# Hybrid decoder step: weights earlier in the load order, first unit in two token parts, and three reorderings

## The chip, the cores and the metric

The kernel runs on one core of a Trainium2 chip. The metric is the time of one execution in microseconds (us) of the device; the number that counts is the median of several executions. The kernel before has a median of 1019.15 us over three executions (1018.39 to 1019.32).

## The reference

One inference step of a one-layer decoder trunk, in float32. 512 prompt tokens and 8 x 4 sample tokens (544 in all, width 1024) share all weights. What matters here, cut down:

```
h = rmsnorm(x, norm_mix)
xr, gr, q, k, v, iq, ik, iw, ga, gb = split(h @ w_in)
A = (rg_lru(conv4(xr)) * gelu(gr)) @ w_rnn_out
sel = top_k(sum_h w[h] * relu(iq[h] . ik[s]))     # the indexer, causal
B = softmax(q.k[sel] + bias) . v[sel] @ w_att_out # per head
x += (sigmoid(ga)*A + sigmoid(gb)*B) @ w_o
x += (silu(rmsnorm(x) @ w_gate) * (rmsnorm(x) @ w_up)) @ w_down
x += sigmoid(rmsnorm(x) @ w_ple_gate) * (p @ w_ple_proj)
y = rmsnorm(x, norm_final)
```

The outputs are y, the new keys, values and index keys, and the recurrent states, for both groups of tokens.

## The kernel before

**Numbers.** Every float32 operand of a large product is split into a rounded high part and the remainder, the low part. A product is made of three: high weights by high operand, high by low, low by high. All tokens lie on the columns (544, as two halves of 272), the model's width on 8 chunks of 128 partitions.

**Units.** The weights are cut into units of 8 chunks of 128 x 128 (512 KB), numbered in the order of their use, in a ring of four buffers. SP loads a unit (`load`), ScalarE rounds it (`round_weights`), GpSimd subtracts (`lower_weights`), TensorE multiplies (`run`): 48 products of 272 columns. The semaphores `w_hi`, `w_lo`, `w_used` count units. Units 0 to 3 are the index queries, unit 4 the index keys, then q, k, v and the rest; 0 to 4 use the raw, not yet normalized tokens, with the norm's gain multiplied into the weights. For units 0 and 1 ScalarE and VectorE make high and low weights chunk by chunk (`gained_hi`, line 678, `gained_lo`, line 1218; `w_first` counts the first seven chunks of unit 0). For units 2 to 4 GpSimd multiplies by the gain first (`gained_weights`, line 1799).

**The start.** SP issues, in order, the gain, the sample tokens, four tiles of 128 prompt tokens, units 0 and 1, small parameters, units 2 and 3, and later the pages of the cache's index keys. TensorE turns the token tiles (`raw_turn`, line 1979), in the order of `raw_jobs`: a prompt tile in two jobs of four 128 x 128 blocks, the sample tokens in one job of eight small ones. ScalarE rounds what was turned (`raw_hi`, line 673), VectorE subtracts (`raw_lo`, line 1206). In between stand products of ones (`warm`, line 2063), which write a bank that nobody reads. After the last turns `run(0)` and `run(1)` follow. In unit 1, ahead of chunk 6, TensorE waits for the scaled diagonals (`s_diag`) and spreads the tokens' factors over all partitions (line 2094); VectorE copies them (line 1268) and scales unit 0's result by them (`scaled_queries`, line 1229).

**The factors.** ScalarE squares the token tiles with a sum (line 689). VectorE makes mean and inverse (lines 1194, 1195), ScalarE the root (`start_root`, line 664), VectorE five diagonals (line 1265). On VectorE the mean stands behind the copies of the turned tokens 1, 2 and 3 (`raw_copy`, line 1210); GpSimd adds up tile 0 and the sample tokens (`raw_sum`, line 1805).

**The attention's end.** Heads and blocks of the prompt's attention are 32 steps, laced between the units of the merge gates. For a step TensorE turns the probabilities, ScalarE copies them out (`attend_turned`, line 963), TensorE multiplies with the values (line 2354). ScalarE also makes the tanh of the gate units (`gate_tanh`, line 988). Each engine's order is written out by hand; nothing is planned at run time.

Of the kernel before, what the change touches and what calls it, by code (L numbers as in the profile page):

```python
# [10 lines left out]
ALU = mybir.AluOpType  # L11
# [159 lines left out]
def hybrid_decoder_step(nc, a, o):  # L171
# [131 lines left out]
    with ctx:  # L303
# [67 lines left out]
        def bank(job):  # L371
            return psX[AUX[job] % 2]
# [29 lines left out]
        def got_tile(eng, t, it=0):  # L402
            eng.wait_ge(w_used, LAST_UNIT[t] + 1 + 4 * it)
# [34 lines left out]
        def gain_rows(cols):  # L438
# [4 lines left out]
        U["pp2"] = FIRST[("pp", DC // 2)]  # L443

        h_last = (0, U["wo"], FIRST[("down", 0, True)])
        raw_jobs = [(0, 0), (0, 1), (TT, 0), (1, 0), (1, 1), (2, 0), (2, 1), (3, 0), (3, 1)]
        raw_bank = {(0, 0): psX[0], (0, 1): psX[1], (TT, 0): psD[:, 0, :], (1, 0): psD[:, 2, :], (1, 1): psD[:, 3, :],
                    (2, 0): held[:, 0, :], (2, 1): held[:, 1, :],
                    (3, 0): bank(("h", 3, 0)), (3, 1): bank(("h", 3, 1))}

        def columns(t):

# [16 lines left out]
        def _(sp):  # L469
            def load(n, it=0):  # L470

                _, _, (w, r0, rc, c0, cc, _, _) = UNITS[n]
                if n >= RING:
                    sp.wait_ge(w_lo, n - RING + 1 + 4 * it)
                columns = slice(c0, c0 + cc) if isinstance(it, int) else bass.ds(c0 + 2 * P * it, cc)
                src = a[w][0, P * r0:P * (r0 + rc), columns].rearrange("(c p) n -> p c n", p=P)
                sp.dma_start(wraw[:, n % RING, 0:rc, 0:cc], src).then_inc(w_loaded[n % RING], 16)
# [8 lines left out]
            sp.dma_start(gain8[:], a["norm_mix"][0].rearrange("(c p) -> c p", p=P)).then_inc(gain_in, 16)  # L486
            sp.dma_start(xtok[0:NS, TT, :], a["x_sample"].rearrange("b j d -> (b j) d")).then_inc(x_in[TT], 16)
            for t in range(TT):
                sp.dma_start(xtok[:, t, :], a["x_prompt"][0, P * t:P * (t + 1), :]).then_inc(x_in[t], 16)
            load(0)  # L490
            load(1)
            for row, name in ((R_MIX, "norm_mix"), (R_FFN, "norm_ffn"), (R_PLE, "norm_ple"), (R_CB, "conv_b"),
                              (R_BA, "b_rg_a"), (R_BX, "b_rg_x"), (R_LAM, "lru_lambda")):
# [146 lines left out]
        def _(act):  # L640
# [61 lines left out]
            sc.activation(stat[:, 32:33], stat[:, 33:34], ACT.Sqrt)  # L702
            start_square(TT)
            start_square(0)
            for t, k in raw_jobs[:-1]:
                raw_hi(t, k)
            act.wait_ge(gain_ok, 1)
            gained_hi(0, 0)
            raw_hi(TT - 1, 1)
            for c in range(1, DC):  # L710
                gained_hi(0, c)
            for c in range(DC):
                gained_hi(1, c)
            start_square(1)
            start_square(2)
            start_square(3)
            round_weights(2)
            start_root()
            round_weights(3)

            def decay_start():
# [300 lines left out]

            for i in range(2 * DC):
                kind, j, _ = TILES[FIRST_TILE["gb"] + i]
                if kind == "gb":
                    gate_tanh(DC + j, FIRST_TILE["gb"] + i)
                if i == 0:
                    attend(STEPS - 1)
                    attend(STEPS)
                elif i == 1:  # L1030
                    attend(STEPS + 1)
                    attend(STEPS + 2)
                round_weights(n + RING)
# [148 lines left out]
        def _(dve):  # L1182
# [33 lines left out]
            def gained_lo(n, c):  # L1216
                dve.wait_ge(gw_hi, DC * n + c + 1)
                ins = v.scalar_tensor_tensor(wlo[:, n, c, :], wraw[:, n, c, :], gainT[:, c:c + 1],  # L1218
                                             whi[:, n, c, :].bitcast(F32), ALU.mult, ALU.subtract)
                if c == DC - 1:  # L1220
                    ins.then_inc(w_lo, 1)
                elif n == 0:
                    ins.then_inc(w_first, 1)

            def scaled_queries(j):

                t = NTH[("iq", j, False)]
                got_tile(dve, t)
                read_tile(v.tensor_tensor(two(iqT[:, j, :]), two(rb[:]), acc(t), ALU.mult), t)

            def normal_rows(c):
# [10 lines left out]
                v.tensor_tensor(h_lo[:, c, :], hmul[c % 2][:], h_hi[:, c, :].bitcast(F32), ALU.subtract)\  # L1242
                    .then_inc(hn_lo, 1)

            for t, k in raw_jobs[:-1]:
                raw_lo(t, k)
            dve.wait_ge(gain_ok, 1)
            gained_lo(0, 0)
            raw_lo(TT - 1, 1)
            for c in range(1, DC):  # L1250
                gained_lo(0, c)
            raw_copy(1, 0)
            raw_copy(1, 1)
            for c in range(DC):
# [529 lines left out]
        def _(pool):  # L1784
# [65 lines left out]
            link(g_.memset(mask0[:], 0.0))  # L1850
            link(causal(mask0[:], OFF))
            pool.wait_ge(gain_ok, 1)
            raw_sum(0)
            raw_sum(TT)
            gained_weights(2)
            gained_weights(3)
            pool.wait_ge(w_lo, 2)
            lower_weights(2)
            lower_weights(3)
            gained_weights(RING)  # L1860
# [103 lines left out]
        def _(pe):  # L1964
# [16 lines left out]
            operands = {"r": (r_hi, r_lo), "h": (h_hi, h_lo), "y": (act_hi, act_lo), "m": (act_hi, act_lo), "f": (act_hi, act_lo),  # L1981
                        "p": (p_hi, p_lo)}

            def wait_operand(n, c):

                kind = TILES[UNITS[n][0]][0]
                firsts = (FIRST[("gate", 0)], U["pg"])
                if n == 0:
                    if c % 4 == 0:
                        pe.wait_ge(r_ok, raw_jobs.index((TT - 1, c // 4)) + 1)  # L1990
                    if c < DC - 1:
                        pe.wait_ge(w_first, c + 1)
                    else:
                        pe.wait_ge(w_lo, 1)
                elif n == U["q"]:
                    pe.wait_ge(hn_lo, c + 1)
                elif n in firsts:
                    pe.wait_ge(g_lo, DC * firsts.index(n) + c + 1)
                elif n == FIRST[("rnn", 0)]:
                    pe.wait_ge(y_lo, c + 1)  # L2000
                elif n == FIRST[("att", 0)]:
                    pe.wait_ge(o_lo, c + 1)
                    job_read(pe, "so")
                elif n == U["wo"]:
                    pe.wait_ge(m_lo, c + 1)
                elif n == U["pp"]:
                    job_read(pe, ("p", TT - 1))
                    job_read(pe, ("p", TT))
                elif n in (FIRST[("down", 0, False)], FIRST[("down", 0, False)] + 1):
                    pe.wait_ge(f_lo, c + 1)  # L2010
                elif n in (FIRST[("down", 0, True)], FIRST[("down", 0, True)] + 1):
                    pe.wait_ge(f_lo, FA + c + 1)

            def run(n, it=0, begin=0, end=UC):

                t, part, (_, _, rc, _, cc, operand, k0) = UNITS[n]
                parts = len(TILES[t][2])
                s = n % RING
                if begin == 0:
                    if part == 0 and t >= 2:  # L2020
                        pe.wait_ge(tile_read[t % 2], t // 2 + 2 * it)
                    if not (isinstance(it, int) and n == 0):
                        pe.wait_ge(w_lo, n + 1 + 4 * it)
                b0 = 2 * (t % 2)
                if operand == "o":
                    hi, lo = act_hi[:, 8:FA, :], act_lo[:, 8:FA, :]
                else:
                    hi, lo = operands[operand][0][:], operands[operand][1][:]
                for c in range(begin, min(rc, end)):
                    wait_operand(n, k0 + c)  # L2030
                    for w, m in ((whi, hi), (whi, lo), (wlo, hi)):
                        for half in range(2):
                            ins = te.matmul(psD[0:cc, b0 + half, 0:HT], w[:, s, c, 0:cc],  # L2033
                                            m[:, k0 + c, HT * half:HT * (half + 1)],
                                            start=(part == 0 and c == 0 and w is whi and m is hi),
                                            stop=(part == parts - 1 and c == rc - 1 and w is wlo))
                if end >= rc:
                    ins.then_inc(w_used, 1)
# [21 lines left out]
            def warm(times, blocks=2):  # L2060

                for _ in range(times):
                    te.matmul(psD[:, 1, 0:blocks * P], ones[:], ones[:].unsqueeze(1).broadcast_to([P, blocks, P]),
                              start=True, stop=True)

            def token_turn(kind, src, t):
# [10 lines left out]
            pe.wait_ge(ident_ok, 1)  # L2077
            pe.wait_ge(gain_in, 16)
            turn(psD[:, 2, 0:DC], gain8[:]).then_inc(gain_col, 1)
            warm(3)  # L2080
            for t, k in raw_jobs:
                raw_turn(t, k)
                if k or t == TT:
                    warm(1, 1)
            warm(2)
            run(0)
            pe.wait_ge(x_ok_v, 2)
            run(1, end=6)
            pe.wait_ge(x_ok_v, 4)
# [447 lines left out]
```

## Time and profile before

| | |
|---|---|
| median of three executions | 1019.15 us |
| the profiled execution | 1013.91 us |
| its span | 1012.2 us |
| busy: TensorE, VectorE, ScalarE, GpSimd | 998.1, 518.3, 423.1, 448.7 us |
| the same as shares of the span | 99%, 51%, 42%, 44% |
| TensorE's granted clock, mean of the span | 0.997 |
| DMA | 101.98 MB, mean 101 GB/s |

The span runs from the first to the last instruction of the program; the execution's time holds a little more. A busy TensorE means that products are in flight, not that they are at their peak. Where TensorE is busy 99% of the time, its few gaps, and the stretches at a lower clock, are what other engines and the transfers can still cost; the busy shares of the others say little.

### The profile page before, as it was taken

How to read it: one execution, taken by the hardware profiler on the slowest of the kernel's cores; microseconds unless marked ns; L12 is line 12 of the kernel's file. 1: busy time of each engine (PE TensorE's matmuls, PEld its weight loads, DVE VectorE, ACT ScalarE, POOL GpSimd, SP SyncE). 2: the span in 40 equal slices, each digit the busy share in tenths (PEclk: the TensorE clock that was granted, in tenths of full speed). 3: DMA queues.
4: the chain of work that ended last, by engine and by line, in shares of the span. 5: the costliest groups of instructions: out<-in, count | busy, mean ns of one | idle time of the engine just before them, and what ended most of it. 6: DMA issues, size and time to landing. Idle time of an engine off the chain costs nothing.

```text
span 1012.2 us, 19324 instructions
## 1 busy us (share of the span) xinstructions
PE 998.1 (99%) x7838; PEld 956.9 (95%) x7838; DVE 518.3 (51%) x812; ACT 423.1 (42%) x722; POOL 448.7 (44%) x301
## 2 busy tenths in 40 slices
PE   8999999999999999999999999999999999999997
PEld 7977997899998899899999999999999999999997
DVE  6758897688984343333564233332001333334565
ACT  6443244889974344333245222322112222233545
POOL 4532531386795454343444443343343344244440
PEclk9999999999999999999999999999999999999999
DMA  7653376532234215053434322322333222222502
GB/s 204 207 114 100 89 216 182 147 92 66 82 84 111 57 49 125 2 136 96 141 94 131 99 84 83 95 67 79 88 111 105 84 83 67 66 79 60 165 4 89
DMA packets 168767, 101.98 MB, mean 101 GB/s; under 512 B 12634, under 2 KB 160770, under 8 KB 168434
## 3 DMA queue, kind: packets, MB, share of 16 engines
q1 hardware_dynamic: 168690, 100.91, 35.1%
q8 instruction: 54, 0.88, 0.4%
q14 instruction: 23, 0.19, 0.1%
HBM read 93.26 MB, written 7.63 MB: 100 GB/s over the span
## 4 chain that ended last, share of the span: by engine, by line
PE 94%; DVE 2%; DMA 2%; ACT 1%; issue 1%; SPq 0%; DVEq 0%; ACTq 0%
PE psD L2033 84%; PE psX L2259 1%; PE psX L1979 1%; PE psX L2330 1%; PE held L1979 1%; PE held L2354 1%; PE psX L2145 1%; PE psD L2464 1%; DMA wraw<-in_w_in 1%; DMA x<-x_saved 1%; DVE wlo L1218 1%; PE held L2215 0%; PE held L2273 0%; DVE act_lo L1571 0%; DMA kpg<-in_cache_k 0%
## 5 line engine op out<-in xcount | busy, mean ns | idle before, releaser
L1818 POOL TENSOR_TENSOR wlo<-wraw,whi 128x1024 fp32r<-128x1024 f32 (+3 forms) x211 | 384.7, 1835 | 474.3 <-ACT whi L661 472.9
L2033 PE MATMUL psD<-h_hi,whi 128*128 128x272 f32 x1504 | 319.5, 294 | 0.0
L2033 PE MATMUL psD<-h_hi,wlo 128*128 128x272 f32 x1504 | 311.1, 288 | 0.0
L2033 PE MATMUL psD<-h_lo,whi 128*128 128x272 f32 x1504 | 310.4, 288 | 0.0
L661 ACT CAST whi<-wraw 128x1024 fp32r<-128x1024 f32 (+4 forms) x163 | 152.8, 938 | 236.4 <-PE psD L2033 219.0
L2033 PEld LDWEIGHTS psD<-h_hi,whi 128*128 128x128 f32 x1504 | 236.6, 188 | 11.5 <-issue 9.6
L2033 PEld LDWEIGHTS psD<-h_lo,whi 128*128 128x128 f32 x1504 | 236.3, 188 | 0.0
L2033 PEld LDWEIGHTS psD<-h_hi,wlo 128*128 128x128 f32 x1504 | 235.1, 189 | 0.0
L2033 PE MATMUL psD<-act_hi,whi 128*128 128x272 f32 x672 | 140.6, 290 | 0.7 <-DVE act_lo L1571 0.5
L2033 PE MATMUL psD<-act_hi,wlo 128*128 128x272 f32 x672 | 139.1, 288 | 0.0
L2033 PE MATMUL psD<-act_lo,whi 128*128 128x272 f32 x672 | 138.6, 288 | 0.0
L2033 PEld LDWEIGHTS psD<-act_hi,whi 128*128 128x128 f32 x672 | 105.6, 189 | 1.3 <-DVE act_lo L1571 0.7
L2033 PEld LDWEIGHTS psD<-act_lo,whi 128*128 128x128 f32 x672 | 105.6, 188 | 0.0
L2033 PEld LDWEIGHTS psD<-act_hi,wlo 128*128 128x128 f32 x672 | 105.0, 189 | 0.0
L1686 DVE TENSOR_TENSOR x<-x,psD 128x544 f32<-128x544 f32 x16 | 11.5, 721 | 99.5 <-PE psD L2033 99.5
L1086 ACT ACTIVATE sg<-sg 128x544 f32<-128x544 f32 x22 | 14.5, 659 | 111.1 <-DVE sg L1637 111.1
L1665 DVE TENSOR_TENSOR hmul<-sg,psD 128x544 f32<-128x544 f32 x22 | 15.9, 721 | 85.2 <-PE psD L2033 85.2
L1668 DVE TENSOR_TENSOR act_lo<-hmul,act_hi 128x544 f32 (+1 forms) x20 | 44.7, 2233 | 18.5 <-ACT act_hi L1011 18.5
L1637 DVE TENSOR_TENSOR sg<-rb,psD 128x544 f32<-128x544 f32 x28 | 20.2, 721 | 62.4 <-PE psD L2033 62.4
L1518 DVE CUSTOM_DVE_ANT_0 pr<-psX,tm 128x128 f32<-128x128 f32 (+3 forms) x32 | 15.5, 486 | 53.3 <-PE psX L2330 53.0
L1910 POOL TENSOR_TENSOR tm<-th,score 128x256 f32<-128x256 f32 (+2 forms) x24 | 24.5, 1026 | 26.0 <-DVE stat L1518 26.0
L963 ACT COPY pT<-held 128x128 f32<-128x128 f32 (+3 forms) x32 | 13.6, 424 | 45.5 <-PE held L1979 45.4
(307 smaller groups left out, 1139.2 us busy)
## 6 DMA issues: line engine op xcount, KB each, us to landing
wraw<-in_w_in SPq DMA_DIRECT2D x48, 512.0 KB, 4.5
wraw<-in_w_ffn_gate SPq DMA_DIRECT2D x22, 512.0 KB, 3.8
wraw<-in_w_ffn_up SPq DMA_DIRECT2D x22, 512.0 KB, 3.8
wraw<-in_w_ffn_down SPq DMA_DIRECT2D x16, 384.0 KB, 3.3
wraw<-in_w_ffn_down SPq DMA_DIRECT2D x16, 320.0 KB, 3.1
kpg<-in_cache_k SPq DMA_DIRECT2D x16, 256.0 KB, 3.0
wraw<-in_w_rnn_out SPq DMA_DIRECT2D x8, 512.0 KB, 4.6
wraw<-in_w_o SPq DMA_DIRECT2D x8, 512.0 KB, 6.4
```

The lines of the kernel that those rows point to most:

```text
L661: sc.copy(whi[:, n % RING, 0:rc, 0:cc], wraw[:, n % RING, 0:rc, 0:cc]).then_inc(w_hi, 1)
L963: sc.copy(pT[s % 2][:, 0:block_of(s) + 1, :].rearrange("p k t -> p (k t)"), psX[2][:, 0:w])\
L1086: sc.activation(sg[k % 2][:], sg[k % 2][:], ACT.Silu).then_inc(act_ok, 1)
L1518: read_job(v.tensor_tensor_reduce(pr[st % 3][:, 0:w], bank(("qk", st))[:, 0:w], tm[st % 2][:, 0:w], -1.0, 3.0e38, ALU.add, ALU.min, stat[: ...
L1637: read_tile(v.tensor_tensor(two(sg[k % 2][:]), two(rb[:]), acc(t), ALU.mult), t)
L1665: read_tile(v.tensor_tensor(two(hmul[k % 2][:]), two(sg[k % 2][:]), acc(t), ALU.mult), t)
L1668: v.tensor_tensor(chunk(act_lo, f - 1), hmul[(k - 1) % 2][:], chunk(act_hi, f - 1).bitcast(F32), ALU.subtract).then_inc(f_lo, 1)
L1686: read_tile(v.tensor_tensor(two(x[:, j, :]), two(x[:, j, :]), acc(t), ALU.add), t)
L1818: ins = g_.tensor_tensor(wlo[:, s, r0:r1, 0:cc], wraw[:, s, r0:r1, 0:cc], whi[:, s, r0:r1, 0:cc].bitcast(F32), ALU.subtract)
L1910: g_.tensor_tensor(tm[s % 2][:, 0:w], th[h % 2][:, SEQ - w:SEQ], m[:], ALU.add).then_inc(tm_ok, 1)
L1979: return te.transpose(out, src, ident[0:rows, 0:rows])
L2033: ins = te.matmul(psD[0:cc, b0 + half, 0:HT], w[:, s, c, 0:cc], m[:, k0 + c, HT * half:HT * (half + 1)], start=(part == 0 and c == 0 and w ...
```

## The change

- `raw_jobs`: the sample tokens' turns come after tile 1; their bank in PSUM is another, and so is that of the warming products.
- SP issues unit 0 ahead of token tile 2.
- ScalarE and VectorE round and subtract the first five jobs, then all of unit 0's weights, then the other four jobs.
- TensorE runs unit 0 in two parts: tokens 0 to 255, with the turns of tiles 2 and 3 ahead of chunks 3 and 6, then tokens 256 to 543. Some warming products go.
- Unit 1's products wait for each chunk of weights, not for all eight.
- Unit 0's result is read in two operations.
- ScalarE's root comes ahead of the rounding of unit 2.
- GpSimd's token sums wait for unit 0's low weights, and its multiplies of units 2 and 3 for unit 1's.
- At the attention's end ScalarE makes the last step's copy ahead of a gate's tanh.

```diff
-        raw_jobs = [(0, 0), (0, 1), (TT, 0), (1, 0), (1, 1), (2, 0), (2, 1), (3, 0), (3, 1)]
+        raw_jobs = [(0, 0), (0, 1), (1, 0), (1, 1), (TT, 0), (2, 0), (2, 1), (3, 0), (3, 1)]
+        first_cut = 2 * P
@@ SP
             for t in range(TT):
+                if t == 2:
+                    load(0)
                 sp.dma_start(xtok[:, t, :], ...).then_inc(x_in[t], 16)
-            load(0)
             load(1)
@@ ScalarE
-            for t, k in raw_jobs[:-1]:
+            for t, k in raw_jobs[:5]:
                 raw_hi(t, k)
             act.wait_ge(gain_ok, 1)
-            gained_hi(0, 0)
-            raw_hi(TT - 1, 1)
-            for c in range(1, DC):
+            for c in range(DC):
                 gained_hi(0, c)
+            for t, k in raw_jobs[5:]:
+                raw_hi(t, k)
...
             start_square(3)
+            start_root()
             round_weights(2)
-            start_root()
             round_weights(3)
...
+                if i == 1:
+                    attend(STEPS + 1)
                 if kind == "gb":
                     gate_tanh(DC + j, FIRST_TILE["gb"] + i)
...
                 elif i == 1:
-                    attend(STEPS + 1)
                     attend(STEPS + 2)
@@ VectorE (the order of raw_lo and gained_lo changes as on ScalarE)
-                if c == DC - 1:
-                    ins.then_inc(w_lo, 1)
-                elif n == 0:
-                    ins.then_inc(w_first, 1)
+                ins.then_inc(w_lo if c == DC - 1 else w_first, 1)
...
+                if j == 0:
+                    v.tensor_tensor(iqT[:, 0, 0:first_cut], rb[:, 0:first_cut], psD[:, 0, 0:first_cut], ALU.mult)
+                    read_tile(v.tensor_tensor(iqT[:, 0, first_cut:T], rb[:, first_cut:T], psD[:, 1, 0:T - first_cut],
+                                              ALU.mult), t)
+                    return
@@ GpSimd
             pool.wait_ge(gain_ok, 1)
+            pool.wait_ge(w_lo, 1)
             raw_sum(0)
             raw_sum(TT)
+            pool.wait_ge(w_lo, 2)
             gained_weights(2)
             gained_weights(3)
-            pool.wait_ge(w_lo, 2)
             lower_weights(2)
@@ TensorE
+                elif n == 1:
+                    pe.wait_ge(*((w_first, DC + c) if c < DC - 1 else (w_lo, 2)))
...
-            warm(3)
-            for t, k in raw_jobs:
+            warm(2)
+            for t, k in raw_jobs[:5]:
                 raw_turn(t, k)
-                if k or t == TT:
+                if k:
                     warm(1, 1)
-            warm(2)
-            run(0)
+            for part, (c0, c1) in enumerate(((0, first_cut), (first_cut, T))):
+                for c in range(DC):
+                    if part == 0 and c in (3, 6):
+                        raw_turn(2 + c // 6, 0)
+                        raw_turn(2 + c // 6, 1)
+                    wait_operand(0, c, part)
+                    for w, m in ((whi, r_hi), (whi, r_lo), (wlo, r_hi)):
+                        ins = te.matmul(psD[:, part, 0:c1 - c0], w[:, 0, c, :], m[:, c, c0:c1],
+                                        start=(c == 0 and w is whi and m is r_hi), stop=(c == DC - 1 and w is wlo))
+            ins.then_inc(w_used, 1)
             pe.wait_ge(x_ok_v, 2)
             run(1, end=6)
```

## Rows read from the trace of the kernel before

**Rows 1.** Stretches: us, busy time of each engine, granted clock, DMA share, GB/s.

```profile
19.90:22.50 2.60, 0.00 (x0) 0.00 (x1) 2.60 (x6) 2.12 (x4) 1.33 (x2) 1.00 0.11 25
22.50:28.70 6.20, 6.17 (x37) 6.20 (x38) 3.58 (x11) 1.14 (x2) 4.70 (x3) 0.72 0.55 137
428.00:440.00 12.00, 10.81 (x94) 10.53 (x94) 2.13 (x3) 3.66 (x7) 3.69 (x2) 1.00 0.72 199
```

**Rows 2.** The chain that ended last, first 60 us: start, us, what.

```profile
3.53 8.76 DMA wraw<-in_w_in
...
17.00 5.39 DVE wlo L1218 x8
...
22.53 6.28 PE psD L2033 x36
28.81 1.45 PE held L2094 x12
...
32.59 18.18 PE psD L2033 x144
```

**Rows 3.** DMA issues of the second, then the third prompt tile; last, us to landing.

```profile
xtok<-in_x_prompt SPq DMA_DIRECT2D x1, 512.0 KB, 5.7
...
xtok<-in_x_prompt SPq DMA_DIRECT2D x1, 512.0 KB, 6.6
```

**Rows 4.** Timeline of the first 21 us: start, us, engine, line, operation.

```profile
1.65 1.84 SPq L489 DMA_DIRECT2D xtok<-in_x_prompt  x4
...
7.68 0.68 PE L1979 MATMUL psD<-ident,xtok 32*128 32x32 f32 x8
...
8.61 1.04 PE L1979 MATMUL psD<-ident,xtok 128*128 128x128 f32 x8
...
13.14 4.50 ACT L678 ACTIVATE whi<-wraw,gainT 128x128 fp32r<-128x128 f32 x15
...
13.89 1.92 DVE L1218 SCALAR_TENSOR_TENSOR wlo<-wraw,gainT,whi 128x128 fp32r<-128x128 f32 x7
...
15.72 1.28 DVE L1210 COPY x<-psD 128x512 f32<-128x512 f32 x2
...
20.99 0.19 ACT L689 ACTIVATION_READ_ACCUMULATOR junk<-xtok 128x1 f32 x1
```

**Rows 5.** Timeline near 17 us, GpSimd's multiplies and one subtraction of VectorE.

```profile
17.19 4.00 POOL L1799 TENSOR_TENSOR wraw<-wraw,gainT 128x1024 f32<-128x1024 f32 x2 [4.92 <-DMA wraw<-in_w_in]
...
17.44 1.99 DVE L1218 SCALAR_TENSOR_TENSOR wlo<-wraw,gainT,whi 128x128 fp32r<-128x128 f32 x1
```

**Rows 6.** Timeline from 22 to 26.4 us, the way to the diagonals.

```profile
22.46 2.39 POOL L1818 TENSOR_TENSOR wlo<-wraw,whi 128x1024 fp32r<-128x1024 f32 x1 [1.27 <-DVE wlo L1218]
...
24.70 0.17 DVE L1194 TENSOR_SCALAR stat<-stat 128x5 f32<-128x5 f32 x1
...
25.25 1.03 ACT L661 CAST whi<-wraw 128x1024 fp32r<-128x1024 f32 x1
25.37 1.01 DVE L1265 TENSOR_SCALAR diag<-ident,stat 128x128 f32<-128x128 f32 x5 [0.28 <-ACT stat L664]
```

**Rows 7.** Timeline near 300 us, a scalar operation of VectorE beside GpSimd.

```profile
299.94 2.38 POOL L1818 TENSOR_TENSOR wlo<-wraw,whi 128x1024 fp32r<-128x1024 f32 x1
...
300.13 2.28 DVE L1526 TENSOR_SCALAR pr<-pr,stat 128x128 f32<-128x128 f32 x1
```

**Rows 8.** The chain's last part: products of 256 and 288 columns.

```profile
988.34 8.86 PE psD L2464 x72
```

**Rows 9.** Timeline of the attention's end.

```profile
426.00 0.60 PE L1979 MATMUL held<-ident,pr 128*128 128x128 f32 x4
...
428.15 0.62 ACT L988 ACTIVATE sg<-psD 128x544 f32<-128x544 f32 x1 [2.34 <-PE psD L2033]
428.67 0.58 ACT L963 COPY pT<-held 128x512 f32<-128x512 f32 x1
429.30 1.09 PE L2354 MATMUL held<-pT,vtok 128*64 128x128 f32 x16 [1.19 <-ACT pT L963]
```

More of the change, by code:

```diff
@@ L445, in hybrid_decoder_step @@
         h_last = (0, U["wo"], FIRST[("down", 0, True)])
-        raw_jobs = [(0, 0), (0, 1), (TT, 0), (1, 0), (1, 1), (2, 0), (2, 1), (3, 0), (3, 1)]
-        raw_bank = {(0, 0): psX[0], (0, 1): psX[1], (TT, 0): psD[:, 0, :], (1, 0): psD[:, 2, :], (1, 1): psD[:, 3, :],
+        raw_jobs = [(0, 0), (0, 1), (1, 0), (1, 1), (TT, 0), (2, 0), (2, 1), (3, 0), (3, 1)]
+        raw_bank = {(0, 0): psX[0], (0, 1): psX[1], (TT, 0): psD[:, 1, :], (1, 0): psD[:, 2, :], (1, 1): psD[:, 3, :],
                     (2, 0): held[:, 0, :], (2, 1): held[:, 1, :],
                     (3, 0): bank(("h", 3, 0)), (3, 1): bank(("h", 3, 1))}
+        first_cut = 2 * P
         def columns(t):
@@ L1243, in normal_lo @@
                     .then_inc(hn_lo, 1)
-            for t, k in raw_jobs[:-1]:
+            for t, k in raw_jobs[:5]:
                 raw_lo(t, k)
             dve.wait_ge(gain_ok, 1)
-            gained_lo(0, 0)
-            raw_lo(TT - 1, 1)
-            for c in range(1, DC):
+            for c in range(DC):
                 gained_lo(0, c)
+            for t, k in raw_jobs[5:]:
+                raw_lo(t, k)
             raw_copy(1, 0)
@@ L1982, in _, with wait_operand @@
                         "p": (p_hi, p_lo)}
-            def wait_operand(n, c):
+            def wait_operand(n, c, part=0):
                 kind = TILES[UNITS[n][0]][0]
@@ L1989, in wait_operand @@
                     if c % 4 == 0:
[L1990 to L1994, printed above, removed]
+                        pe.wait_ge(r_ok, raw_jobs.index((TT - 1 if part else 1, c // 4)) + 1)
+                    if part == 0:
+                        pe.wait_ge(*((w_first, c + 1) if c < DC - 1 else (w_lo, 1)))
+                elif n == 1:
+                    pe.wait_ge(*((w_first, DC + c) if c < DC - 1 else (w_lo, 2)))
                 elif n == U["q"]:
@@ L2021, in run @@
                         pe.wait_ge(tile_read[t % 2], t // 2 + 2 * it)
-                    if not (isinstance(it, int) and n == 0):
+                    if not (isinstance(it, int) and n <= 1):
                         pe.wait_ge(w_lo, n + 1 + 4 * it)
@@ L2062, in warm @@
                 for _ in range(times):
-                    te.matmul(psD[:, 1, 0:blocks * P], ones[:], ones[:].unsqueeze(1).broadcast_to([P, blocks, P]),
+                    te.matmul(psD[:, 0, 0:blocks * P], ones[:], ones[:].unsqueeze(1).broadcast_to([P, blocks, P]),
                               start=True, stop=True)
@@ L2079, in _ @@
             turn(psD[:, 2, 0:DC], gain8[:]).then_inc(gain_col, 1)
-            warm(3)
-            for t, k in raw_jobs:
+            warm(2)
+            for t, k in raw_jobs[:5]:
                 raw_turn(t, k)
-                if k or t == TT:
+                if k:
                     warm(1, 1)
-            warm(2)
-            run(0)
+            for part, (c0, c1) in enumerate(((0, first_cut), (first_cut, T))):
+                for c in range(DC):
+                    if part == 0 and c in (3, 6):
[6 more added lines that the diff above has]
+            ins.then_inc(w_used, 1)
             pe.wait_ge(x_ok_v, 2)
```

## The prediction

> **What bounds the kernel now.** I read the page's first part: TensorE is the engine that is busy nearly all the span, so a change pays only where TensorE waits, or where its clock is low. The chain of waits says where that is: in the first 60 us it runs over a DMA, then over VectorE, and over TensorE alone from 22.53 us [rows 2]. The reader is to see three things. The first weight tile lands at 3.53 + 8.76 = 12.29 us. Eight subtractions of the second unit (line 1218) take 5.39 us and end at 22.39. The 36 products behind them take 6.28 us, while 144 later ones take 18.18, or 0.126 us each; 36 should take 4.5. The stretches show why: TensorE is idle from 19.9 to 22.5, and from 22.5 to 28.7 its mean granted clock is 0.72 [rows 1], which, between the levels of 2.4 and 1.2 GHz, is 56% of 6.2 us, 3.5 us, at the low one. So the clock's fall costs 6.28 - 4.5 = 1.75 us. From 28.81 on TensorE works without a gap worth naming until the attention's end; there it waits 1.19 us for a copy on ScalarE [rows 9].
>
> **The change part by part**, in the profiled execution's own time (span 1012.2 us, execution 1013.91). The three runs shown have a median of 1019.15, 5.24 us above it; I take that difference as unchanged.
>
> *First weights third.* Four token tiles are issued 0.46 us apart from 1.65 [rows 4]; the second lands at 2.11 + 5.7 = 7.8, the third at 2.57 + 6.6 = 9.2 [rows 3]. The weights now have the third place. Their landing is bounded by 9.2, and by today's 12.29. I take 9.2 to 9.7, near the row of that place. Token tiles 2 and 3 move back one place, to at most 12.3, the place that the weights had; they are used at 12.3 and 14.4 (below). SP issues the same transfers, and what stands behind the second weights keeps its place.
>
> *The first unit.* The second token tile's eight turns take 1.04 us, the sample tokens' eight 0.68 [rows 4]. From 7.9, with one warm product between, TensorE is done at 9.9. ScalarE then casts and is free for the weights at 10.3, after they have landed. One chunk costs it 0.40 us, with a new one each (4.50 - 0.40)/14 = 0.29; VectorE's subtraction 0.35, each (1.92 - 0.35)/6 = 0.26 [rows 4]. So chunk 0 is at TensorE at 11.2, chunk 7 ready at 13.1. Products of 256 and 288 columns take 8.86/72 = 0.123 us [rows 8], so the split into 24 + 24 costs nothing beside 48 of 0.126. The last four groups of turns move inside, 0.52 each: six chunks and three groups end at 11.2 + 2.2 + 1.56 = 15.0, the fourth at 15.5, the first part at 16.2. Tile 3's cast and subtraction need about 0.6 each: 16.3 and 16.9. Part two starts at 16.4 and ends at 16.4 + 24 x 0.128 = 19.5.
>
> *The second unit.* ScalarE is past the last cast at 16.0 and weighs in eight more chunks until 18.3. VectorE makes the two copies (1.28 for two, 0.60 apart [rows 4]) from 16.9 to 18.1 and then the eight subtractions. Today two of these are stretched to the length of a GpSimd multiply, 1.99 for 0.35 while GpSimd runs 4.00 us [rows 5]; GpSimd now waits until they are done, so they take 7 x 0.26 + 0.35 = 2.2 and end at 20.2, call it A (22.39 today). TensorE now takes them chunk by chunk: the first is there at 18.5, so at 19.5 nothing holds it, and six chunks end at 19.5 + 4.5 = 24.1. That is where today's 28.81 stands.
>
> *What is late next.* Then TensorE needs the scaled diagonals (line 2094). VectorE's four copies run from A to 22.6; the squares on ScalarE, 3.6 us that ended at 21.18 [rows 4], end at 18.3 + 3.6 = 22.0. At 22.6 comes the small mean (line 1194). But GpSimd, held back until A, now multiplies units 2 and 3 from 20.3 to 24.3 (4.00 [rows 5]). A scalar operation of VectorE from SBUF to SBUF can be held for a whole GpSimd instruction: at 300.13 one of 128 columns took 2.28 us and ended at 302.41, where GpSimd ended at 302.32 [rows 7]. Whether one of five elements is held, the row does not tell: at 24.70 it took 0.17 and ended at 24.87, GpSimd at 24.85 [rows 6]. Bounds: ends at 22.8, or at 24.3. I take 24.3, after the held kin. The Trainium skill, "VectorE: DVE Perf Modes", What auto-detection actually checks, says a single-source operation with both ends in SBUF takes both ports if its outermost sizes are even or equal; five to five is equal, so by that rule it is held. By it the sum below stands; without it the slow rival's.
>
> From there the order of today repeats: today mean at 24.70, cast of unit 2 at 25.25, five diagonals from 25.37 for 1.01 [rows 6]. The root now stands ahead of the cast, which thus starts at 24.7 and ends at 25.7; GpSimd, which needs the cast, is idle in between and the diagonals run free, 24.8 to 25.8. TensorE starts them at 25.9 after 1.8 us of waiting, 2.9 earlier than 28.81. What follows is today's (two chunks, the parameter turns), and unit 2's low weights are there at 25.8 + 2.39 = 28.2 [rows 6], before 29.6, when TensorE asks. The first query tile is read by two operations in place of one; the extra one costs at most a copy, 0.7 us, ends before 29.6, and is bounded below by nothing.
>
> *Clock.* 2.6 us idle was followed by the low clock, 1.19 us at 429 was not [rows 1, 9]. For 1.8 us the bounds are 0 and 1.75; the nearer row is 1.19, so I take 0. The warm products that are dropped cost 0 for the same reason; the thinner work before 11.2 is the same unknown.
>
> *The attention's end.* Today ScalarE sits until 428.15 for the next tile's tanh and copies the last block only at 428.67, though its turns ended at 426.60; TensorE waits 1.19 and starts at 429.30 [rows 9]. Ahead of the tanh the copy runs 426.7 to 427.3, so the products start at 428.1: 1.2 gained. The tanh starts no later. Behind it stand the output copy, which waits for the products, and the next cast; both come earlier.
>
> *Carried through.* Units 2 on are bound by TensorE (144 products without a break [rows 2]), and SP's page loads keep their own pace. Sum: 2.9 - 0.1 for TensorE's start + 1.2 = 4.0. 1013.91 - 4.0 = 1009.9; on the median 1019.15 - 4.0 = **1015.1**, 0.39% faster.
>
> **The rivals.**
>
> *Diagonals held one by one (slower).* If the mean is not held, it ends at 22.8, the root lets the cast run 23.1 to 24.1, and GpSimd goes on at 24.3 without a gap. The five diagonals start at 23.2 and are of the kind that is held [rows 7]; one passes after each GpSimd instruction. GpSimd still has two subtractions of 2.39 [rows 6] and one multiply of about half a 2.0, so the last passes near 24.3 + 2 x 2.39 + 1.1 + 0.5 = 30.7. TensorE starts them at 30.8, 2.0 later than today, after 6.7 us idle, so the clock falls as today, 1.75, now behind line 2094 and not before it. Net 2.0 + 1.75 - 1.2 = 2.6 slower: 1021.7. It decides if the cast ends before GpSimd's second multiply, 0.2 us apart in my sum. For it: the operation's 0.17 shows no stretch of its own. Against: the held kin. Chance 0.15.
>
> *The clock falls once more.* The 1.8 us wait or the thin start brings the low clock: 1.75 back, 1016.8. For it: the fall after 2.6. Against: none after 1.19. Chance 0.25.
>
> *No wait at all.* If neither mean nor diagonals are held, they are ready at 23.2 + 1.0 = 24.2 and TensorE goes on at 24.3: 4.5 - 0.1 + 1.2 = 5.6 gained, 1013.5. Against it stand [rows 7]. Chance 0.08.
>
> *The early weights are not early.* If they land as late as 12.29, or a token tile ends last, 2.0 of the startup's gain goes and the wait at the diagonals moves with it: 1019.15 - 2.0 = 1017.2, and 1018 if later units then wait for GpSimd, which starts units 2 and 3 later than its 17.19 [rows 5] in any case. For it: the transfers overlap, the second lands 5.7 us behind its issue [rows 3]. Against: the third place landed at 9.2. Chance 0.12.
>
> **How the numbers follow.** The forecast has 0.40, with its own range 1014.2 to 1016.0. Below it lies the case at 1013.5, above it 1016.8, 1017 to 1018 and 1021.7. The range 1013.0 to 1019.0 leaves out the slow rival and tails. A measurement of this kernel can tell about 0.2%, 2.0 us, from no change: faster is below 1017.1, slower above 1021.2. Faster: 0.40 + 0.08 + most of 0.25, less tails: 0.68. Slower: most of 0.15: 0.12. Within: 0.20.
>
> **What would show it.** First high weights on ScalarE near 10.3 and the first product near 11.2 (first part late: the landing was wrong). Subtractions of unit 2 at 0.35 each, none at 1.99. Line 1194 long, ending with GpSimd's second multiply, and a TensorE gap near 24 us of about 1.8; if line 1194 is 0.17 long and the line 1265 operations are 2 us each, the slow rival holds. The granted clock after that gap. At about 425 no wait of line 2354 for the copy. The prediction is wrong if line 2094 starts after 27.5 or unit 2 waits for its low weights.

## The result, and the profile after

| | before | after |
|---|---|---|
| median, us | 1018.41 | 1010.41 |
| lowest to highest | 1012.37 to 1019.36 (12 runs) | 1009.09 to 1014.85 (12 runs) |
| profiled execution, its span | 1013.91, 1012.2 | 1012.17, 1010.5 |

The ratio after to before is 0.9944, interval 0.9924 to 0.9964: faster, where 1015.1 was forecast, in a range of 1013.0 to 1019.0. The time lies 2.6 us below the range. The ratio of the two medians is lower still, 0.992. They differ because the times of the kernel before fall into two groups, 1012.4 to 1013.1 and 1018.1 to 1019.4, and a median falls into the one or the other. That is the first thing the forecast had not taken in; the experiments below are about it.

The chain that ended last, of the kernel after: start, us, what.

```profile
17.25 2.10 DVE wlo L1222 x8
...
21.74 1.48 DVE stat L1198
...
23.70 1.02 DVE diag L1271 x5
...
24.86 1.69 PE held L2109 x12
26.55 2.73 PE psD L2040 x12
...
30.29 19.72 PE psD L2040 x144
```

The eight subtractions of unit 1 take 2.10 us in place of 5.39 [rows 2]. The small mean, 0.17 before [rows 6], takes 1.48. The scaled diagonals (line 2109, before 2094) start at 24.86 in place of 28.81 [rows 2].

The timeline of the kernel after: first the start of unit 0, then the mean between GpSimd's second multiply and its first subtraction.

```profile
9.22 2.45 ACT L681 ACTIVATE whi<-wraw,gainT 128x128 fp32r<-128x128 f32 x8
...
10.43 0.35 PE L2099 MATMUL psD<-r_hi,whi 128*128 128x256 f32 x1 [1.51 <-DVE wlo L1222]
...
21.28 1.90 POOL L1805 TENSOR_TENSOR wraw<-wraw,gainT 128x1024 f32<-128x1024 f32 x1
21.66 1.55 DVE L1198 TENSOR_SCALAR stat<-stat 128x5 f32<-128x5 f32 x1
...
24.68 2.36 POOL L1824 TENSOR_TENSOR wlo<-wraw,whi 128x1024 fp32r<-128x1024 f32 x1 [1.50 <-ACT whi L664]
```

The mean ends where the second multiply ends, at 23.2. The five diagonals (line 1271, 23.70 to 24.72) stand in the pause of 1.50 us in which GpSimd waits for the cast behind the root.

Stretches of the kernel after, columns as in [rows 1].

```profile
23.40:24.86 1.46, 0.09 (x1) 0.03 (x1) 1.04 (x6) 1.40 (x3) 0.18 (x1) 1.00 0.20 45
...
26.85:30.29 3.44, 3.44 (x21) 3.11 (x19) 3.38 (x6) 1.30 (x2) 3.44 (x3) 0.50 0.53 137
30.29:33.67 3.38, 3.38 (x16) 3.38 (x16) 3.28 (x5) 2.70 (x5) 0.19 (x1) 0.50 0.21 48
```

TensorE waits 1.37 us for the diagonals, and in this execution its clock is at the lower level, 1.2 GHz, from 26.85 to 33.67. In the five of the 12 runs with a mean clock of 0.999 or more the time is 1009.1 to 1009.8; the other seven lie at 1010.3 to 1014.9.

The chain at the attention's end, kernel after: the products with the values follow with no wait, 427.46 in place of 429.30 [rows 9].

```profile
425.95 1.51 PE psD L2040 x12
427.46 1.02 PE held L2369 x16
```

### The profile page after: what moved, and what is told of

It is laid out like the page before. It is cut to its first block, busy times and chain, and to the rows that moved or that the text cites. A ratio compares the mean times of both kernels' runs of the same rounds, so it can differ in the third digit from the quotient of the medians.

```text
span 1010.5 us, 19302 instructions
## 1 busy us (share of the span) xinstructions
PE 997.3 (99%) x7826; PEld 956.1 (95%) x7826; DVE 518.6 (51%) x813; ACT 423.2 (42%) x722; POOL 447.2 (44%) x301
## 4 chain that ended last, share of the span: by engine, by line
PE 94%; DVE 2%; DMA 1%; ACT 1%; issue 0%; SPq 0%; DVEq 0%; ACTq 0%
PE psD L2040 83%; PE psX L1986 2%; PE psX L2274 1%; PE held L1986 1%; PE psX L2345 1%; PE held L2369 1%; PE psX L2160 1%; PE psD L2479 1%; DMA x<-x_saved 1%; DMA xtok<-in_x_prompt 0%; PE held L2230 0%; PE held L2288 0%; DVE x L1214 0%; DVE act_lo L1577 0%; DMA kpg<-in_cache_k 0%
## 5 line engine op out<-in xcount | busy, mean ns | idle before, releaser
L1692 DVE TENSOR_TENSOR x<-x,psD 128x544 f32<-128x544 f32 x16 | 11.5, 721 | 99.5 <-PE psD L2040 99.5
L1643 DVE TENSOR_TENSOR sg<-rb,psD 128x544 f32<-128x544 f32 x28 | 20.2, 721 | 62.4 <-PE psD L2040 62.4
```

Source lines behind the costliest of these rows:

```text
L1643: read_tile(v.tensor_tensor(two(sg[k % 2][:]), two(rb[:]), acc(t), ALU.mult), t)
L1692: read_tile(v.tensor_tensor(two(x[:, j, :]), two(x[:, j, :]), acc(t), ALU.add), t)
```

## The experiments

Each kernel was timed beside the kernel before on the same chip; times are medians.

**What splits the times of the kernel before?** The first theory was TensorE's clock.

`e1`: the kernel before, unchanged.

> The kernel before, unchanged. Its twelve timed runs stand in two groups, 1012.4 to 1013.1 and 1018.1 to 1019.4, and the one whose trace was read is of the lower. Theory C (clock): the groups differ in TensorE's clock near the start alone, so in the upper group the mean granted clock is lower by about 5.5 x 2 / 1013 = 1.1 points of a hundred than in the lower one, and a trace of the upper group shows some 11 us more at the low level before 45 us. Rival D (elsewhere): the clock is the same in both groups, 0.997, and the 5.5 us stand in a wait further on.

`e2`: six products of ones in the kernel before, in TensorE's wait ahead of unit 1.

```diff
+            def fill(out, times):
+                for _ in range(times):
+                    te.matmul(out, ones[:], ones[:].unsqueeze(1).broadcast_to([P, 2, P]), start=True, stop=True)
...
             pe.wait_ge(x_ok_v, 2)
+            fill(psD[:, 2, 0:2 * P], 6)
             run(1, end=6)
```

> The kernel before with six products of ones (2.6 us) in TensorE's idle between the first and the second unit, into the bank that the second unit overwrites. Theory C: with the idle filled the clock does not fall, so all runs lie near 1013.9 - 1.75 = 1012 or below and the upper group at 1018 to 1019 is gone: 5 to 7 us under the kernel before by medians. Rival D: the upper group stays, 1017 to 1019, at most 1.75 below.

Measured: `e1` 1018.07 (1012.48 to 1019.58), the kernel before beside it 1014.24 (31 runs, of which 16 at 1011.9 to 1014.2 and 15 at 1016.7 to 1019.5). `e2` 1016.37 (1012.27 to 1019.95), ratio 1.0011 (0.9988 to 1.0034). The upper group stays, so the low clock behind the filled wait does not make it. Inside the lower group the clock does show: beside `e1`, the eight of its runs with a mean clock of 1.000 took 1011.9 to 1013.1 us, the eight at 0.997 or 0.998 took 1013.4 to 1014.2. The two profiles fell into different groups, and that points to the cause. `e1` (lower group, 1012.48), timeline, then chain:

```profile
17.00 2.08 POOL L1799 TENSOR_TENSOR wraw<-wraw,gainT 128x1024 f32<-128x1024 f32 x1 [4.66 <-DMA wraw<-in_w_in]
...
17.24 1.99 DVE L1218 SCALAR_TENSOR_TENSOR wlo<-wraw,gainT,whi 128x128 fp32r<-128x128 f32 x1
```

```profile
17.06 5.39 DVE wlo L1218 x8
...
22.59 4.75 PE psD L2033 x36
27.35 1.45 PE held L2094 x12
...
31.12 18.18 PE psD L2033 x144
```

`e2` (upper group), the same two views:

```profile
17.27 3.15 POOL L1799 TENSOR_TENSOR wraw<-wraw,gainT 128x1024 f32<-128x1024 f32 x1 [4.96 <-DMA wraw<-in_w_in]
...
17.79 0.34 DVE L1218 SCALAR_TENSOR_TENSOR wlo<-wraw,gainT,whi 128x128 fp32r<-128x128 f32 x1
```

```profile
16.56 2.10 DVE wlo L1218 x8
...
22.80 5.70 DVE diag L1265 x5
...
28.64 2.15 PE held L2100 x12
...
34.14 18.21 PE psD L2033 x144
```

In `e1` GpSimd's multiply and VectorE's first subtraction start together (17.00 and 16.98); the next subtraction is held, 1.99 for 0.34, the eight take 5.39, and everything behind them comes when GpSimd is idle. In `e2` the subtractions began 0.8 us before the weights landed. Now the multiply is the one held (3.15 for 1.90), and the eight take 2.10. But then mean and diagonals run while GpSimd is busy, and the five diagonals take 5.70 in place of 1.01. Unit 2 starts 3.0 us later. Theory E: which engine gets through first depends on how far the subtractions are when the weights of unit 2 land; nothing in the program fixes this order, and it makes the two groups.

The other three profiles in which the kernel before's order is open fit. The first subtraction began 0.27 us ahead of the multiply in the profiled execution before and at the same time in `e7`, both with 5.39 us for the eight; in `e4`, whose start is that of the kernel before, it began 0.91 us ahead. There the chain is that of the upper group:

```profile
16.89 2.10 DVE wlo L1219 x8
...
23.14 5.65 DVE diag L1266 x5
...
35.78 18.21 PE psD L2034 x144
```

**Testing theory E.** `e7`: the kernel before, with the root ahead of the cast. `e8`: the kernel before, with GpSimd's wait ahead of its multiplies. `e5`: the changed kernel, with the cast ahead of the root again.

```diff
# e7 (e5 is the same pair of lines, the other way round, in the changed kernel)
-            round_weights(2)
             start_root()
+            round_weights(2)
# e8
+            pool.wait_ge(w_lo, 2)
             gained_weights(2)
             gained_weights(3)
-            pool.wait_ge(w_lo, 2)
```

> The kernel before with one edit: the root is issued ahead of ScalarE's cast of unit 2. Theory E (order at 17 us): the before has two courses. If GpSimd's first multiply comes with VectorE's first unit-1 subtraction, the eight subtractions are stretched to 5.39 us and the diagonals run free later (1.01 us for five; 1012 to 1014). If the subtractions are under way first, they take 2.10, but then the five diagonals are held one by one behind GpSimd's subtractions (5.65 to 5.70 us; 1016.5 to 1019.5). With the root ahead of the cast GpSimd has no subtraction to run while the diagonals are made, so the second course must lose the held diagonals: five in about 1.0 us, ended near 23.8, and the scaled-diagonal products then start near 24.5 in place of 28.6 to 28.9. So E expects no run above 1015: runs of the first course stay at 1012 to 1014, runs of the second come to 1009 to 1011. Rival D2 (the upper group comes from elsewhere, a DMA or the clock for reasons of its own): the upper group at 1017 to 1019.5 stays in about half of the runs.

> The kernel before with one edit: GpSimd waits for the low weights of unit 1 ahead of its multiplies of units 2 and 3 and not behind them. Theory E: the eight subtractions are then never stretched (2.1 us), GpSimd multiplies from about 19 to 23 and subtracts right behind it until 27.6, so the diagonals are held one by one in every run: only the upper group is left, 1016.5 to 1019.5, and the lower one (1012 to 1014) is gone; in the profile five diagonals take 5.6 to 5.8 us and TensorE starts the scaled-diagonal products at 28.5 to 29.5. Rival D2: both groups stay, about half and half.

> The changed kernel with one edit undone: ScalarE's cast of unit 2 stands ahead of the root again. Theory E: GpSimd goes from its multiplies (19.4 to 23.2) to its subtractions without a pause, the five diagonals from 23.7 are held one by one, 5.7 us in place of 1.02, TensorE starts line 2109 near 29 in place of 24.86, and the clock falls behind the 5.5 us wait: 3.5 to 7 us above the changed kernel's 1009 to 1010.4, so 1013 to 1017, nearly all of the change's gain lost. Rival (the root's place is no matter, the gain comes from the early weights and the split first unit): within 1 us of the changed kernel.

Measured, the kernel before at 1018.09 (26 runs, 1012.5 to 1019.5):

- `e7` 1010.84: four runs at 1008.97 to 1009.40, four at 1012.29 to 1012.88, none above. Ratio 0.9936 (0.9912 to 0.9960). No run of the upper group is left, and half of the runs lie below the lower one, as E says. The profile is of the slower four, with the subtractions at 5.39; the others have no profile.
- `e8` 1018.81 (1017.22 to 1019.71), ten runs, all in the upper group.
- `e5` 1019.51 (1018.40 to 1022.12): one pair of lines costs the changed kernel all its gain and more. E had the direction and the mechanism, but it forecast 1013 to 1017.

The timeline of `e8` shows how diagonals are held, one behind each of three GpSimd instructions (the fourth and fifth run free):

```profile
22.90 2.37 POOL L1818 TENSOR_TENSOR wlo<-wraw,whi 128x1024 fp32r<-128x1024 f32 x1
25.23 2.34 POOL L1818 TENSOR_TENSOR wlo<-wraw,whi 128x1024 fp32r<-128x1024 f32 x1
27.52 1.15 POOL L1799 TENSOR_TENSOR wraw<-wraw,gainT 128x576 f32<-128x576 f32 x1
...
23.47 1.88 DVE L1265 TENSOR_SCALAR diag<-ident,stat 128x128 f32<-128x128 f32 x1 [0.27 <-ACT stat L664]
25.27 2.37 DVE L1265 TENSOR_SCALAR diag<-ident,stat 128x128 f32<-128x128 f32 x1
27.57 1.18 DVE L1265 TENSOR_SCALAR diag<-ident,stat 128x128 f32<-128x128 f32 x1
```

The chain of `e8` shows what that costs:

```profile
29.24 3.04 PE held L2094 x12
...
35.66 18.21 PE psD L2033 x144
```

Of the 4.5 us by which unit 2 starts later than in `e1` (35.66 for 31.12), 1.9 is the later start of the products with the diagonals (29.24 for 27.35). The other 2.6 is TensorE's clock, 0.50 from 28.9 to 34 us, behind a wait of 4.9 us: these twelve products take 3.04 for 1.45. So the clock is more than half of the difference between the two profiles, but it follows from the held diagonals. The profiled execution is the fastest of the ten; what the others, at a mean clock of 0.992 to 0.996, add to it was not profiled.

And in `e5` the chain and one stretch show why it is dearer than forecast: behind 6.0 us of idle TensorE the low clock lasts 11.5 us and more.

```profile
24.05 5.62 DVE diag L1271 x5
...
29.80 3.03 PE held L2109 x12
...
36.87 20.21 PE psD L2040 x144
```

```profile
29.80:41.30 11.50, 11.50 (x52) 10.88 (x53) 7.86 (x13) 5.11 (x9) 0.45 (x1) 0.50 0.46 108
```

**Which parts of the change pay?** `e10`: the edits of `e7` and `e8` together, in the kernel before: no early weights, no split unit, the attention as it was. `e6`: the changed kernel without GpSimd's wait. `e4`: the kernel before, with the attention's edit alone.

```diff
# e6
-            pool.wait_ge(w_lo, 2)
             gained_weights(2)
             gained_weights(3)
+            pool.wait_ge(w_lo, 2)
# e4
+                if i == 1:
+                    attend(STEPS + 1)
...
                 elif i == 1:
-                    attend(STEPS + 1)
```

> The kernel before with two edits alone: the root ahead of ScalarE's cast of unit 2, and GpSimd's wait for the low weights of unit 1 ahead of its multiplies. The weights, the first unit and the attention stay as before. Theory E: neither of the two courses is left. The subtractions take 2.1 us (17.0 to 19.1), GpSimd multiplies from 19.2 to 22.9, the mean is held until 22.9, the diagonals run free until 24.5, and the scaled-diagonal products start near 24.6, the time at which the unit's products end: all runs between 1008.9 and 1010, none at 1012 to 1013 and none above, so the whole gain of the change without its early weights, split unit and attention. Rival F (the early weights and the split first unit make a good part of the gain): 1011 to 1013.

> The changed kernel without GpSimd's wait for the low weights of unit 1 ahead of its multiplies of units 2 and 3. Theory E: the order at 17 us is open again. Where the multiply comes first the eight subtractions take about 5.4 us, TensorE waits for them inside unit 1 and line 2109 starts 2 to 3 us later: 1011.5 to 1013.5. Where the subtractions come first it is as the changed kernel, 1009 to 1011. So two groups, neither above 1014, since the root still stands ahead of the cast. Rival (the wait does nothing, GpSimd's weights land late enough in any case): all runs as the changed kernel.

> The kernel before with one edit of the change, the last block's copy ahead of the tanh. The prediction's term: 1.2 us less, in both groups of runs, so 1011.2 to 1011.9 and 1017 to 1018, and no wait of the values' products for the copy in the trace. Rival: the stages behind are bound by the reload of x, and the gain is given back: 0.

Measured: `e10` 1009.98 (1009.10 to 1010.74, 12 runs), ratio 0.9955 (0.9936 to 0.9974), no run near either old group. Its chain:

```profile
17.26 2.10 DVE wlo L1218 x8
...
21.75 1.48 DVE stat L1194
...
24.88 1.69 PE held L2094 x12
...
28.90 18.18 PE psD L2033 x144
```

With the weights in their old place the subtractions start at 17.26 and the diagonals at 24.88; with the early weights at 17.25 and 24.86. In both the copies of the turned tokens stand just ahead of the subtractions on VectorE. So the early weights and the split unit bought nothing there; theory E's two edits are the gain, but for about 1 us at the attention's end (below). The early weights only let TensorE finish unit 1's products sooner and wait longer for the same diagonals: 0.30 us in `e10`, 1.37 in the changed kernel, and of these two profiles only the one with the longer wait has the low clock behind it.

`e6` 1012.99 (1011.14 to 1016.80), ratio 0.9988 (0.9968 to 1.0009): without the wait the median is 2.6 us higher, though the two kernels were not timed beside each other. How the wait does this in the changed kernel is not shown. In the one profile the eight subtractions take 3.08 us for 2.10, but the mean is free (0.09), and line 2109 starts 7.2 us behind the first subtraction, where the changed kernel takes 7.6. That execution was late before: its first product came at 11.99 for 10.43, and its clock was 0.50 from 13 to 16 us. Two things differ from what was expected: no run lies at 1009 to 1011, and four are above 1014, with mean clocks of 0.993 to 0.995. These four were not profiled, and their cause stays open. In the kernel before the wait's part is plainer: half of `e7`'s runs lie at 1012.3 to 1012.9, the profiled one with the slow subtractions, and none of `e10`'s.

`e4` 1015.85 (1011.14 to 1018.04), ratio 0.9991 (0.9967 to 1.0015): both groups stay, and the about 1 us of this edit can't be told from none by the times. The traces tell it. From the end of unit 2's 144 products to the end of the span the six profiles without the edit (before, `e1`, `e2`, `e7`, `e8`, `e10`) take 961.4 to 961.8 us, the seven with it (after, `e3` to `e6`, `e11`, `e12`) 960.2 to 960.5: about 1.1 us. (`e9` is left out; TensorE waits 1.2 us there for VectorE near 49 us.)

**What is left to gain?** `e3`: three products of ones in the changed kernel's 1.37 us wait. `e12`: these, and five warm products in the 1.5 us ahead of the first product. `e9`: no fills; GpSimd's multiply of unit 3 behind its subtraction of unit 2. `e11`: the five warm products, and the multiply of unit 3 behind the diagonals.

```diff
# e3, e12 (e12 also has the warm(5) of e11)
+            fill(held[:, 0, 0:2 * P], 3)
             pe.wait_ge(s_diag, TT + 1)
# e9
             gained_weights(2)
-            gained_weights(3)
             lower_weights(2)
+            gained_weights(3)
# e11
+            warm(5)
             for part, (c0, c1) in enumerate(((0, first_cut), (first_cut, T))):
...
             gained_weights(2)
+            pool.wait_ge(s_diag, TT + 1)
             gained_weights(3)
```

> The changed kernel with three products of ones (1.3 us) in its idle of 1.37 us ahead of line 2109. Theory C: no fall of the clock behind the idle, so all runs lie near 1009.2, where the changed kernel's runs with a mean clock of 0.999 to 1.000 lie, and none at 1012 or above. Rival D, or a fall that comes from the thinner work before 11 us: as the changed kernel, 1009 to 1015 with a median of 1010.4.

> The changed kernel with five warm products ahead of the first unit's products, where TensorE now idles 1.5 us, and three ones-products in the 1.4 us ahead of line 2109. If the low clock between 11 and 14.5 that one profile of the changed kernel with one fill showed comes from that first idle, all runs come to 1008.6 to 1009.4, and the upper ones of that kernel (1010.6 to 1011.0) go. If the low clock there has another origin (the turns of 128 columns at 5 to 9 us), the spread of 1008.7 to 1011.0 stays.

> The changed kernel with GpSimd's multiply of unit 3 moved behind its subtraction of unit 2. If the small mean is held by GpSimd's second multiply alone, it is now free: about 0.2 us long at 21.8 in place of 1.48, diagonals done near 23.5, no wait (under 0.3 us) of TensorE before line 2109, no low clock behind it: 1008 to 1009, below the fill's 1009.32, and with a spread under 1 us. If the mean waits for something else (the squares on ScalarE, or GpSimd's first multiply runs later than thought), the wait of about 1.4 us and the spread of 1009 to 1015 stay. Risk: unit 2's or 3's low weights come late for TensorE (subtraction of unit 2 from about 23.4 to 25.8, asked for near 29), then TensorE would wait ahead of unit 2 or 3.

> The changed kernel with GpSimd's multiply of unit 3 behind the five diagonals, and five warm products ahead of the first unit's products. The mean is then free (0.2 us in place of 1.48), the diagonals end near 23.5, TensorE has no wait ahead of line 2109, and the cast of unit 3 no longer stands in ScalarE's way. The early weights then pay for the first time: 1.3 us less than the kernel with two fills, 1007.3 to 1008.3, with a spread under 1 us. If it stays at 1009, another wait takes the place (unit 2's low weights, due near 29, are made from about 25.5 to 27.9).

Measured: `e3` 1009.32 (1008.67 to 1011.00), `e12` 1009.97 (1009.51 to 1010.88, all at a mean clock of 0.999 or more), `e9` 1011.44 (1009.41 to 1012.36; 1008 to 1009 were expected), `e11` 1008.88 (1008.31 to 1010.65). `e3` and `e12` show that the changed kernel's spread up to 1015 is the clock: filled, no run is above 1011.0. `e12`'s median lies 0.6 above the expected 1008.6 to 1009.4; `e3` and `e12` did not run on the same chip, so whether the second fill adds anything to the first is not settled, nor what spreads `e12` over 1.4 us at full clock.

In `e9` the mean is free (0.09 us), but ScalarE's cast of unit 3 now waits for the late multiply, and the cast of the normed tokens stands behind it:

```profile
29.70 1.05 ACT whi L664
30.75 0.55 ACT h_hi L702
31.32 2.48 DVE h_lo L1248
```

Its stretches also show the low clock behind the idle time ahead of the first product, at 11 us (`e3`'s profile has the same):

```profile
9.60:11.00 1.40, 0.01 (x1) 0.04 (x1) 1.40 (x5) 1.39 (x5) 0.00 (x0) 1.00 1.04 352
11.00:14.50 3.50, 3.50 (x17) 3.50 (x18) 1.71 (x7) 1.76 (x6) 1.55 (x1) 0.51 1.17 239
```

`e11`, the version with the lowest median, has neither. Its chain:

```profile
22.00 0.09 DVE stat L1198
...
22.57 1.02 DVE diag L1271 x5
...
23.66 1.90 POOL wraw L1805
25.56 2.36 POOL wlo L1824
...
28.06 18.25 PE psD L2041 x144
```

Unit 2 starts 2.2 us ahead of the changed kernel's 30.29 and 0.8 ahead of `e10`'s 28.90, and GpSimd's subtraction of unit 2, which ends at 27.92, is the next to be late. Its median missed the expected 1007.3 to 1008.3 by 0.6. Beside the same runs of the kernel before its ratio is 0.9940 (0.9918 to 0.9963), `e10`'s 0.9955, `e12`'s 0.9949 (0.9929 to 0.9969). Eight of its ten runs, 1008.31 to 1008.95, lie below every run of `e10` and `e12`; two lie at 1010.6. Whether this edit needs the early weights was not tested: no run has it without them.

## Why the prediction was wrong, step by step

**The step that failed** is the carry to the median: "The three runs shown have a median of 1019.15, 5.24 us above it; I take that difference as unchanged." The profiled execution was of the lower group of the kernel before, the three runs of the upper. The difference is the diagonals held one by one and the low clock behind the wait that they cause (in `e8` 1.9 and 2.6 us at unit 2), and the change takes just that away. `e8` makes them permanent: unit 2 at 35.66 us against 31.12 in `e1`, and 1017.22 against 1012.48 for the two profiled executions. `e7` and `e10` remove them, `e5` brings them back. Had the term been left out, the forecast was the 1009.9 of the profile's own time; the runs of the changed kernel at full clock have 1009.1 to 1009.8. That agreement is in part luck: the products with the diagonals started 1.0 us sooner than forecast, and the median, 1010.41, is of runs of which seven have a lower mean clock. The signs were there: three timed runs within 1 us of each other, none within 4 us of the profile, and the profile's reading of the very course (subtractions at 1.99, [rows 5]) which the runs need not have taken. None of the prediction's own signs of being wrong came: line 2109 (2094 before) started at 24.86 and unit 2 did not wait for its low weights. The path through the start was right; the time that it was added to was not.

**The rival "diagonals held one by one"** had the right mechanism in the wrong kernel. Three GpSimd instructions (two subtractions, one multiply) with one diagonal behind each, an end at 30.7: `e5` has 29.67. It was put into the kernel after, with 0.15; it was the course of about half the runs of the kernel before (by their group, 51 of the 102 timed beside the other kernels).

**Clock.** Forecast 0, bound 1.75. Measured 2.95 in the profiled execution: from TensorE's first product with the diagonals (line 2109, in `e10` 2094) to the end of unit 2's 144 products the kernel after takes 5.43 + 19.72 = 25.15 us, `e10`, which stays at 2.4 GHz, 4.02 + 18.18 = 22.20. Seven of 12 runs have a lower mean clock; whether behind this wait or earlier, the profile tells for one alone. The nearer row (1.19 us idle, no fall) was the wrong guide for 1.37; the rival "clock falls once more" had the right condition at 0.6 of its price. The farther row, 2.6 us idle with the fall behind it, was one of two outcomes as well: behind the same wait 36 products took 6.28 us in the profiled execution before [rows 2] and 4.75 in `e1`. Nor did the dropped warm products cost 0 in every run: `e9`'s fall at 11 us follows an idle time of 1.4 us where five of them stand in `e11` and `e12`. The profiles of `e3` and `e6` have such a fall too, those of the changed kernel, `e5`, `e11` and `e12` have none.

**First weights third.** Too cautious, and beside the point: the first cast at 9.2 (10.3 forecast), the first product at 10.43 (11.2). The subtractions end at 19.35 (20.2), but this comes from their undisturbed 2.10 us, not from earlier weights: in `e10` they end at 19.36.

**The mean held, the diagonals free:** right. Mean until GpSimd's second multiply ends, diagonals 1.02, TensorE from 24.86 after 1.37 us (25.9 and 1.8 forecast). By the rule of the Trainium skill, "VectorE: DVE Perf Modes", What auto-detection actually checks, the operation with five elements takes both ports; 1.48 us beside a multiply and 0.09 in `e11`, with GpSimd idle, agree.

**The order of the two engines** was not argued at all. The rows of one execution [rows 5] were read as the only course; they were one of two, and by `e1` and `e8` these lie 4.5 us apart at unit 2. The Trainium skill, "SBUF — State Buffer", Who interferes with whom, says that the order of issue, and not the shape of an operation, decides who blocks. The traces agree in part: the same two instructions took 2.08 and 1.99 us in `e1`, 3.15 and 0.34 in `e2`. But which engine began first does not settle it here. In `e1` and in the profiled execution before VectorE began first and GpSimd still got through, as the last section shows.

**The attention's end:** right. The 1.2 us of wait are gone [rows 9], and by the traces the edit is worth about 1.1 us at the end of the span; `e10`, without that edit, still has the wait.

## What to carry to other kernels

When the profiled execution and the timed runs differ by more than the gain in question, the difference is a term of the sum with its own cause, and bounds from nothing to all of it. It is not a constant to carry over. Price a wait of TensorE together with the clock behind it: in `e8` a start 1.9 us later cost 4.5. Look in the profile for two engines that meet at a shared resource in an order that no semaphore fixes; a wait that fixes the order, or a gate that keeps the off-path engine idle while the short on-path operations run, can be worth more than earlier data. An edit that starts the chain earlier pays only if the operation that sets the next wait also starts earlier.

## What the runs showed of the hardware

How a GpSimd multiply and a row of eight VectorE subtractions met differed with the lead of the subtractions. The first two subtractions in the profiled execution before, then the last one in `e2`:

```profile
16.92 0.61 DVE L1218 SCALAR_TENSOR_TENSOR wlo<-wraw,gainT,whi 128x128 fp32r<-128x128 f32 x2
```

```profile
18.31 0.35 DVE L1218 SCALAR_TENSOR_TENSOR wlo<-wraw,gainT,whi 128x128 fp32r<-128x128 f32 x1
```

In the profiled execution before, the multiply of 17.19 came behind two subtractions, and the third was held for 1.99 us [rows 5]. In `e1` and `e7`, with a lead of 0.02 us or none, it was the second. In `e2`, with a lead of 0.79 us, the multiply issued at 17.27 took 1.25 us more than its 1.90, the time until the last subtraction was under way (18.31), so four subtractions that began after it passed it. `e4`, with 0.91, is alike: its multiply took 3.02. What decides between the two, the lead or something else, no run shows.

With GpSimd busy, the diagonals on VectorE got through about one behind each GpSimd instruction: in `e8` three of them took 1.88, 2.37 and 1.18 us, each until a GpSimd instruction ended. A wait of TensorE of 2.7 us was followed by the low clock in the profiled execution before and not in `e1`, of the same kernel. The wait of 1.37 us was followed by it in the changed kernel's profile; five of its 12 runs have a mean clock of 0.999 or more.
